# Layer norms of a hybrid encoder layer: gain and offset moved from GpSimd into two VectorE instructions

## The diff under test

Each norm becomes two VectorE instructions of three operands, scalar_tensor_tensor. `center` computes (h - mean) * g and needs no deviation; `spread` multiplies by the inverse deviation and adds b. The gain and offset passes of GpSimd are gone, and it keeps the deviation and the transfers. For "l1", `spread` is run twice from the centered block: in the merge into hbn, and by `residual_l1` at the start of the down phase's first half into htm. The loads of the norm constants are split into three pairs, of which the last two stand behind the first six weight loads.

```diff
--- before.py
+++ after.py
@@ -787,11 +787,27 @@
                 dve.wait_ge(*S.at(("bn1", tag, j, s)))
                 dve.bn_aggr(out=st_(tag, s, 12, 2, R), in_=st_(tag, s, 0, 12, R)).then_inc(*S.up("dve_stat", ("agg", tag, j, s)))
 
+            def center(j, tag, s, buf, gi):
+
+                R = size(j)[2]
+                if (tag, j, s) in (("in", -1, 0), ("l1", -1, 0), ("l2", 0, 0)):
+                    dve.wait_ge(*S.at(("landed", "lnbc", gi // 2)))
+                dve.wait_ge(*S.at(("agg", tag, j, s)))
+                dve.scalar_tensor_tensor(out=buf[0:R, :], in0=buf[0:R, :], scalar=st_(tag, s, 12, 1, R), in1=lnbc[gi][0:R, :],
+                                         op0=ALU.subtract, op1=ALU.mult).then_inc(*S.up("dve_centered", ("cen", tag, j, s)))
+
+            def spread(j, tag, s, buf, gi, out, sem, key):
+
+                R = size(j)[2]
+                dve.wait_ge(*S.at(("cen", tag, j, s)))
+                dve.wait_ge(*S.at(("rstd", tag, j, s)))
+                dve.scalar_tensor_tensor(out=out[0:R, :], in0=buf[0:R, :], scalar=st_(tag, s, 15, 1, R), in1=lnbc[gi + 1][0:R, :],
+                                         op0=ALU.mult, op1=ALU.add).then_inc(*S.up(sem, key))
+
             def normalize(j, tag, s, buf):
-                R = size(j)[2]
-                dve.wait_ge(*S.at(("rstd", tag, j, s)))
-                dve.tensor_scalar(out=buf[0:R, :], in0=buf[0:R, :], scalar1=st_(tag, s, 12, 1, R), scalar2=st_(tag, s, 15, 1, R),
-                                  op0=ALU.subtract, op1=ALU.mult).then_inc(*S.up("dve_normed", ("nrm", tag, j, s)))
+                gi = 0 if tag == "in" else 4
+                center(j, tag, s, buf, gi)
+                spread(j, tag, s, buf, gi, buf, "dve_normed", ("nrm", tag, j, s))
 
             def x_statistics(j, s):
                 before = (j - 1, s) if j >= 1 else ((-1, 0) if s == 0 and j == 0 else None)
@@ -802,7 +818,7 @@
 
             def x_cast(j, s):
                 R = size(j)[2]
-                dve.wait_ge(*S.at(("aff", "in", j, s)))
+                dve.wait_ge(*S.at(("nrm", "in", j, s)))
                 if j == 0 and s == 0:
                     dve.wait_ge(*S.at(("tr", "in", -1, 3)))
                 elif j >= 1:
@@ -937,18 +953,19 @@
                         dve.scalar_tensor_tensor(out=h, in0=h, scalar=2.0 * ALPHA, in1=ps[BK[("wo", j, s, half)]][0:R, :],
                                                  op0=ALU.mult, op1=ALU.add).then_inc(*S.up("dve_residual", ("res1", j, s, half)))
                         if half == 1:
-                            if j >= 0 and (j > 0 or s == 0):
+                            if j > 0:
                                 dve.wait_ge(*S.at(("nrm", "l1", j - 1, s)))
+                            elif j == 0 and s == 0:
+                                dve.wait_ge(*S.at(("hb", "l1", -1, 0)))
                             dve.wait_ge(*S.at(("res1", j, s, 1)))
                             statistics(j, "l1", s, htm[s])
                 for s in range(NS):
-                    normalize(j, "l1", s, htm[s])
-                    dve.wait_ge(*S.at(("nrm", "l1", j, s)))
-                    dve.tensor_tensor(out=htm[s][0:R, :], in0=htm[s][0:R, :], in1=lnbc[2][0:R, :], op=ALU.mult).then_inc(
-                        *S.up("dve_hb", ("affg", "l1", j, s)))
-                    dve.wait_ge(*S.at(("affg", "l1", j, s)))
-                    dve.tensor_tensor(out=hbn[s][0:R, :], in0=htm[s][0:R, :], in1=lnbc[3][0:R, :], op=ALU.add).then_inc(
-                        *S.up("dve_hb", ("hb", "l1", j, s)))
+                    center(j, "l1", s, htm[s], 2)
+                    spread(j, "l1", s, htm[s], 2, hbn[s], "dve_hb", ("hb", "l1", j, s))
+
+            def residual_l1(j):
+                for s in range(4):
+                    spread(j, "l1", s, htm[s], 2, htm[s], "dve_normed", ("nrm", "l1", j, s))
 
             def evacuate_l1(j):
                 Tt = size(j)[0]
@@ -994,7 +1011,8 @@
                             product(i, jc - 1)
                     elif tok[0] == "down" and tok[2] == 0 and tok[3] == 3 and tok[1] == 0:
                         product(i, NFC - 1)
-                        dve.wait_ge(*S.at(("aff", "l1", i, 3)))
+                        residual_l1(i)
+                        dve.wait_ge(*S.at(("nrm", "l1", i, 3)))
                     elif tok[0] == "down" and tok[2] == NFC - 1:
                         half, s = tok[1], tok[3]
                         dve.wait_ge(*S.at(("down", i, s, half)))
@@ -1087,20 +1105,10 @@
                 pool.tensor_tensor(out=st_(tag, s, 15, 1, R), in0=st_(tag, s, 14, 1, R), in1=expo[0:R, :], op=ALU.pow).then_inc(
                     *S.up("pool_stat", ("rstd", tag, j, s)))
 
-            def scale_shift(j, tag, s, h, gi):
-                R = size(j)[2]
-                pool.wait_ge(*S.at(("nrm", tag, j, s)))
-                pool.tensor_tensor(out=h[0:R, :], in0=h[0:R, :], in1=lnbc[gi][0:R, :], op=ALU.mult).then_inc(
-                    *S.up("pool_affine", ("affg", tag, j, s)))
-                pool.wait_ge(*S.at(("affg", tag, j, s)))
-                pool.tensor_tensor(out=h[0:R, :], in0=h[0:R, :], in1=lnbc[gi + 1][0:R, :], op=ALU.add).then_inc(
-                    *S.up("pool_affine", ("aff", tag, j, s)))
-
             def input_norm(j, s):
                 R = size(j)[2]
                 inverse_deviation(j, "in", s)
-                scale_shift(j, "in", s, xr[s % 2], 0)
-                pool.wait_ge(*S.at(("aff", "in", j, s)))
+                pool.wait_ge(*S.at(("nrm", "in", j, s)))
                 lo, hi = rows(j, s)
                 pool.dma_start(out=res_d[lo:hi, :], in_=xr[s % 2][0:R, :]).then_inc(*S.dma(f"residual_stored{s}", ("rstored", j, s)))
 
@@ -1116,21 +1124,13 @@
 
             def output_norm(i, s):
                 inverse_deviation(i, "l2", s)
-                scale_shift(i, "l2", s, htm[s], 4)
-                pool.wait_ge(*S.at(("aff", "l2", i, s)))
+                pool.wait_ge(*S.at(("nrm", "l2", i, s)))
                 pool.dma_start(out=out_d[i * T + s * 128:i * T + (s + 1) * 128, :], in_=htm[s][:, :]).then_inc(
                     *S.dma(f"out_stored{s}", ("stored", i, s)))
 
             def mixer_norm(j):
                 for s in range(size(j)[1]):
                     inverse_deviation(j, "l1", s)
-
-            def mixer_shift(j, s):
-                pool.wait_ge(*S.at(("hb", "l1", j, s)))
-                if s == 0:
-                    pool.wait_ge(*S.at(("glu", j, NFC - 1)))
-                pool.tensor_tensor(out=htm[s][:, :], in0=htm[s][:, :], in1=lnbc[3][:, :], op=ALU.add).then_inc(
-                    *S.up("pool_affine", ("aff", "l1", j, s)))
 
             def halo_sums(i, lo, hi):
 
@@ -1165,7 +1165,6 @@
             pool.dma_start(out=poolw[:], in_=poolw_d).then_inc(*S.dma("poolw_in", ("landed", "poolw")))
             cast_weights(0, 4)
             pool.wait_ge(*S.at(("half", 1)))
-            pool.wait_ge(*S.at(("landed", "lnbc")))
             input_norm(-1, 0)
             load_residual(-1, 0)
             for s in range(4):
@@ -1194,8 +1193,6 @@
                     store_keys(i + 1)
                 if i + 1 < NT:
                     halo_sums(i + 1, 0, NFC)
-                for s in range(4):
-                    mixer_shift(i, s)
                 if i + 2 < NT:
                     for s in range(4):
                         input_norm(i + 2, s)
@@ -1234,12 +1231,17 @@
                 sp.dma_start(out=kslots[sl][:, 1024:1024 + hi - lo], in_=kvv_d[h, :, lo:hi]).then_inc(
                     *S.dma(f"past_in{sl}", ("landed", key)))
 
-            for i in range(6):
-                sp.dma_start(out=lnbc[i][:], in_=lnbc_d[i]).then_inc(*S.dma("lnbc_in", ("landed", "lnbc")))
+            def load_norm(n):
+                for i in (2 * n, 2 * n + 1):
+                    sp.dma_start(out=lnbc[i][:], in_=lnbc_d[i]).then_inc(*S.dma(f"norm_in{n}", ("landed", "lnbc", n)))
+
+            load_norm(0)
             if table is None:
                 return
             for key in wfirst:
                 load_weights(key)
+            load_norm(1)
+            load_norm(2)
             for key in table[3]:
                 begins = kbegins[key] if key[1] == "kv" else wbegins[key]
                 for nxt in begins:
```

## What the kernel has to compute

```
def layer_norm(x, g, b):
    mu = jnp.mean(xf, axis=-1, keepdims=True)
    var = jnp.mean(jnp.square(xf - mu), axis=-1, keepdims=True)
    return ((xf - mu) * lax.rsqrt(var + EPS)).astype(x.dtype) * g + b
...
    h = layer_norm(h, ln_in_g, ln_in_b)
    for i in range(DEPTH):
        t = token_mixer(h, ...)
        h = layer_norm(ALPHA * h + t, ln1_g[i], ln1_b[i])
        f = conv_ffn(h, ...)
        h = layer_norm(ALPHA * h + f, ln2_g[i], ln2_b[i])
    return h[:, N_META:]
```

## Baseline

| | |
|---|---|
| median of 3 runs (lowest, highest) | 3128.47 us (3120.13, 3184.61) |
| the profiled execution, its own time | 3117.89 us |
| its span on the slowest core (the other seven 3096.2 to 3115.0) | 3116.3 us |
| busy share of PE, PEld, DVE, ACT, POOL | 77%, 32%, 62%, 46%, 20% |
| mean granted clock of TensorE | 0.920 |
| one undisturbed step of a merge on TensorE (from 2446.59 to 2451.77) | 5.18 us |
| front1 of a full tile, 80 matmuls | 19.34 us |
| HBM read, written | 401.43 MB, 77.92 MB |

### One profiled run, no edit

The page is one execution under the profiler, slowest core; times in us unless marked ns, Lnnn a source line. Parts: engine busy times, 40 slices in busy tenths (PEclk is TensorE's granted clock), DMA queues, the critical chain, the costliest instruction groups (busy, mean ns, idle before and its releaser), DMA issues.

```text
span 3116.3 us, 43294 instructions; the slowest of 8 cores (3096.2 to 3116.3 us)
## 1 busy us (share of the span) xinstructions
PE 2391.5 (77%) x11008; PEld 1011.5 (32%) x11008; DVE 1920.5 (62%) x2804; ACT 1440.0 (46%) x2911; POOL 628.0 (20%) x652
## 2 busy tenths in 40 slices
PE   0054468778877888798888988888898889898663
PEld 0021124333332333333333333333333334333221
DVE  1125337876787568756776578646775468524871
ACT  0024215532554346543666266753777348782230
POOL 2202201144004400332013400422012300103013
PEclk9996689989998999989999999999999999999897
DMA  8999873345333543444445433454444444344221
GB/s 161 147 213 174 134 161 104 115 130 192 122 100 113 173 152 117 119 146 165 131 110 164 174 125 111 136 164 147 137 118 136 151 150 126 108 109 158 92 85 57
DMA packets 131833, 422.77 MB, mean 136 GB/s; under 512 B 16000, under 2 KB 23424, under 8 KB 130736
## 3 DMA queue, kind: packets, MB, share of 16 engines
q1 hardware_dynamic: 103904, 303.87, 32.2%
q0 software_dynamic: 20320, 94.94, 14.4%
q10 hardware_dynamic: 7376, 21.19, 2.4%
HBM read 401.43 MB, written 77.92 MB: 154 GB/s over the span
## 4 chain that ended last, share of the span: by engine, by line
PE 35%; DVE 28%; DMA 12%; issue 11%; POOL 8%; ACT 4%; DVEq 1%; another core or an unknown queue 0%; SPq 0%; ACTq 0%; POOLq 0%
PE ps L307 11%; PE ps L515 7%; DVE sb_cv L969 7%; DVE sb_cv L966 7%; PE ps L417 5%; PE ps L435 5%; DMA sb_wslot<-wtb 4%; PE ps L499 4%; DVE sb_rec L903 3%; DVE sb_cv L979 3%; POOL sb_htm L1096 2%; POOL sb_htm L1093 2%; PE ps L475 2%; DMA sb_kslot<-kvv 2%; DMA sb_xr<-x 2%
## 5 line engine op out<-in xcount | busy, mean ns | idle before, releaser
L499 PE MATMUL ps<-sb_hTh,sb_wslot 128*128 128x512 bf16 x2816 | 775.4, 392 | 73.7 <-DVE sb_cv L969 57.4
L664 ACT ACTIVATE sb_pt<-ps 128x512 bf16<-128x512 f32 (+5 forms) x1224 | 676.4, 560 | 311.5 <-PE ps L417 275.5
L515 PE MATMUL ps<-sb_wslot,sb_arena 128*128 128x512 bf16 x1408 | 493.3, 391 | 82.1 <-DVE sb_htm L1002 50.7
L307 PE MATMUL ps<-sb_hTx,sb_wslot 128*128 128x512 bf16 (+2 forms) x1872 | 427.2, 379 | 121.7 <-DMA sb_wslot<-wtb 92.8
L499 PEld LDWEIGHTS ps<-sb_hTh,sb_wslot 128*128 128x128 bf16 x2816 | 271.6, 100 | 430.9 <-issue 160.9
L709 ACT ACTIVATE sb_cv<-ps,sb_consts 128x512 f32<-128x512 f32 x352 | 274.6, 780 | 277.0 <-DVE sb_arena L985 233.2
L417 PE MATMUL ps<-sb_qa,sb_kslot 96*128 96x512 bf16 x896 | 349.6, 390 | 63.0 <-ACT sb_pt L664 42.7
L435 PE MATMUL ps<-sb_pt,sb_kslot 128*128 128x512 bf16 x896 | 349.6, 390 | 0.0
L903 DVE RECIPROCAL sb_rec<-ps 64x512 f32<-64x512 f32 (+1 forms) x72 | 217.0, 3014 | 181.5 <-PE ps L435 178.4
L966 DVE SCALAR_TENSOR_TENSOR sb_cv<-ps,sb_consts,sb_cv 128x511 f32<-128x511 f32 x352 | 262.6, 746 | 78.0 <-ACT sb_cv L709 77.2
L307 PEld LDWEIGHTS ps<-sb_hTx,sb_wslot 128*128 128x128 bf16 (+1 forms) x1872 | 177.1, 104 | 349.9 <-issue 183.2
(11 more groups left out here) (107 smaller groups left out, 2831.8 us busy)
## 6 DMA issues: line engine op xcount, KB each, us to landing
sb_wslot<-wtb SPq DMA_DIRECT2D x454, 512.0 KB, 4.2
wtb<-wts POOLq DMA_DIRECT2D x54, 512.0 KB, 29.3
sb_kslot<-kvv SPq DMA_DIRECT2D x96, 256.0 KB, 4.8
sb_kslot<-kvk SPq DMA_DIRECT2D x96, 192.0 KB, 3.6
sb_xr<-x ACTq DMA_DIRECT2D x32, 512.0 KB, 6.1
res<-sb_xr POOLq DMA_DIRECT2D x32, 512.0 KB, 4.9
sb_htm<-res POOLq DMA_DIRECT2D x32, 512.0 KB, 7.0
out<-sb_htm POOLq DMA_DIRECT2D x32, 512.0 KB, 4.4
```

What stands on the lines that cost most here:

```text
L307: ins = pe.matmul(ps[b][0:lhsT(i).shape[1], 0:Tt], lhsT=lhsT(i), rhs=rhs(i), start=i == 0, stop=i == n - 1)
L499: ins = pe.matmul(ps[b][:, :], lhsT=wu[:, kc * 256 + br * 128:kc * 256 + (br + 1) * 128], rhs=hTh[:, kc * T:(kc + 1) * T], start=kc == 0, ...
L515: ins = pe.matmul(ps[b][:, :], lhsT=arena[:, kc * T + s * 128:kc * T + (s + 1) * 128], rhs=wd[:, (kc % 4) * 512:(kc % 4 + 1) * 512], start ...
L664: act.activation(out=p[0:M, n0:Tt], in_=ps[2 + k % 2][0:M, n0:Tt], func=AF.Exp, scale=ATTN_SCALE).then_inc(*S.up("act_exped", sig))
```

## Forecast, written ahead of the run

No one engine bounds it: TensorE, VectorE and GpSimd take turns, with DMA setting the first 440 us. 49 + 21 + 3 + 17 + 13 = 103 us off 3117.9 gives 3015; forecast 3000 to 3033, wider range 2985 to 3050.

## On the chip

Run time went down by 3.3%.

The changed kernel takes 3038.78 us in the median of its four runs (3011.67 to 3219.15), the kernel before 3125.33 in the same comparison (3120.13 to 3184.61). The ratio is 0.9665 with a 95% interval of 0.9623 to 0.9707; repeated later it was 0.9682 (0.9618 to 0.9746). Against the forecast of 3015 that is 11 us more, inside the range.

The account below looks back on a forecast made before the run.

Parts of the forecast that it names:

- Merges: Seven merges, where VectorE interleaves gate products with the previous tile's output norm: 49 us less, bounds 38 and 50.4.
- the followed lag: In merges, VectorE falls 3 us behind TensorE over m = 1 to 3; closest at m = 4, 1 us to spare.
- the first rival: Slow adds in merges and down phases are not GpSimd's doing: 3046 us in all; chance 0.08.
- the slower one: In merges, GpSimd's output issues and deviations hold up the new two-input instructions, 4.7 us each: 3204 us; chance 0.03.
- The price of 1.28 us: Time taken for each center and spread on VectorE; not under 1.22, above 1.5 twice the 512-wide row.
- the last tile's L1 norm: No input projection hides this norm in the last tile; its four blocks get 3 us shorter.
- Down phases: VectorE reaches the change of halves earlier; gains 9, 9, 3, then nothing: 21 us, bounds 5 and 40.
- the floor of 4.5: TensorE's stop at the change of halves that the late x transfer leaves in down phases: 4.5 us.
- then nothing: Down phases after the first three gain 0 us.
- a sign against it: The prediction is wrong if the changed kernel's down phases lengthen; no size given.
- Tail: From the last tile's first output norm to the last output's issue: 13.7 us instead of 30.6, 17 less, 14 to 20.
- Start: First 440 us, set by DMA: GpSimd's dropped wait for all constants and shorter norms win 13 us, bounds 0 and 30.

Follow-up runs that it names:

- only_l2: The kernel before with center and spread for the output norm alone, constants loaded and waited for as in the changed kernel; 0.9742 of the time before.
- gp_passes: The changed kernel with useless 128x992 multiplications on GpSimd, in input norms from tile 2 on and in merges; median 3105.91 us, kernel before 3114.62.
- undo_in: The changed kernel with the input norm as before (gain and offset on GpSimd), L1 and output norm as changed; 0.969 of the time before.
- before3: The kernel before with three buffers for past keys and values instead of two; 0.993 of the time before.
- after3: The changed kernel with three buffers for past keys and values instead of two; 0.9555 of the time before.
- x_early: The changed kernel with x loads for blocks 2 and 3 earlier, block 2's statistics and norm later, last tile's deviations before its stores; 0.9588 of before.
- kslot3: The kernel x_early with a third buffer for past keys and values; 0.9457 of the time before, median 2959.59 us.

## Looking back

### Why the prediction held, point by point

- **Merges**, 49 forecast: 51.0 in the table. The z groups are 5.18 us apart through all steps, as the followed lag said, and only_l2 shows that the whole of it comes with the output norm alone. The prediction told the loss as a wait for the deviation, with slow adds beside it. gp_passes shows that contention by itself can cost as much, though mostly through instructions that the kernel before doesn't have, so the share of each in the 51 us is open. It does remove the first rival (the adds are slow again), and center and spread at 1.27 and 1.28 us remove the slower one. The price of 1.28 us was right. The prediction calls 806 against 1225 ns an agreement with twice the rate; the ratio is 1.5, and no term of the sum used it. The input projection behind the merge became shorter too, a consequence that the sum didn't have (8.8 us with wo and L1, of which 2.9 are the last tile's L1 norm, 3 forecast).
- **Down phases**, 21 forecast (9, 9 and 3): phases 0 to 2 gave 9.5, 9.0 and 5.1. The stop that was left in period 0 is 8.08 us, not 5.5, and 5.94, 4.89 and 4.14 in periods 1 to 3 for the floor of 4.5. The transfer of x is this floor in periods 3 and 4, where VectorE waits for it 3.25 of 4.14 and 4.64 of 4.84 us; in period 1 it is only 0.69 of 5.94, and there the size of the floor was met by chance. only_l2 and undo_in divide the 23.5 us: 13.4 for L1, 7.9 for the input norm, 2.2 for the output norm.
- **The step that failed** is "then nothing" for the late down phases. Phases 4 to 6 became 10.7 us longer in the medians of the cores, 6.7 in their mean, of which some 5 recur. The prediction had named a lengthening as a sign against it, yet had no term for the waits for kslot. before3 and after3 show that these are all of it. Why they grow with the input norm on VectorE is open.
- **Tail**, 17 forecast with 13.7 us of length: 16.8, and 14.0. Its cadence of 3.58 us is store, deviation and spread in turn, and with the deviations ahead of the stores the end is 2.9 us shorter, as expected of x_early.
- **Start**, 13 forecast: 11.1, and 7.1 in the repetition. The size was near, the reason not: neither the dropped wait nor the shorter norms was needed for it, as either alone gives the same.
- **Sum**: 103 forecast, 107 in the median core, 92 in the slowest. The five terms forecast come to 105.3 us. Three that the sum doesn't have, 5.9 us from wo on (without the last L1 norm), 5.4 in the up phases and -9.6 in down phases 3 to 6, leave 1.7 together; that they cancel is luck. The 11 us by which the time missed 3015 are the wider spread of the cores, 42.1 us from fastest to slowest for 20.1 before. Part of it is this execution (22.8 in the repetition, whose slowest core takes 3014.4), and part can be the kslot waits (23.5 in after3): in down phases 4 and 6 they run from 2.1 to 9.4 and 2.3 to 11.8 us over the cores, while in kslot3 the lengths of these phases agree within 1.3 us over the cores.

### What to carry to other kernels

A wide element pass on GpSimd that nobody waits for can still cost more than it relieves, if VectorE runs instructions with two SBUF inputs meanwhile (104 such passes cost 67 us here): put a price on it by what VectorE does beside it. When an experiment brings a loss back, look whether it does so through the same instructions; gp_passes had the size of the old loss and mostly not its place. And when a stage does not answer to an edit, look whether a transfer with too few buffers stands in its way; the third buffer is worth 19 us in down phases 3 to 6 of the kernel before and 25 to 29 in those of the changed one.

### What the runs showed of the hardware

- Beside a GpSimd pass of two tensors a VectorE instruction with two SBUF inputs of 1024 columns goes from 1.28 to 3.10 us and a 525-wide add from 0.705 to 2.375 in the mean. One with an input from PSUM (0.68 us) and the batch statistics (0.67) stay as they are; I had not expected the line to be that sharp. The Trainium skill's rule (GPSIMD Engine Reference, Key points) names the two SBUF inputs, and the trace agrees.
- The two engines take turns in gp_passes. Taken singly, the first two passes above run from 2449.49 to 2451.83 and from 2451.98 to 2455.12 us. The center that starts inside the first, at 2450.50, ends 1.09 us after it; the second pass ends 2.20 us after this center; the spread that starts inside it, at 2453.10, ends 1.08 us after it. Each ends about its own length (1.28, and 2.3 for a pass) after the other.
- GpSimd pays too. The pass of 992 columns that meets the spread takes 3.14 us, the one ahead of it 2.34, and epsilon's addition to one column in the changed kernel, 0.22 to 0.24 us in the tail, averages 569 ns over the program, 0.92 in the 50 of them that overlap in part with a VectorE instruction of two SBUF inputs:

```profile
L1102 POOL TENSOR_SCALAR sb_stat<-sb_stat 128x1 f32<-128x1 f32 x96 | 54.6, 569 | 1081.9 <-DVE sb_stat L788 1081.0
```
- Waits for the past values, with one buffer too few, differ by up to 9.5 us from core to core and lie apart from execution to execution; phase 6 without them agrees within 0.1 us (126.6 on all eight cores of before3 and after3), while phases 4 and 5 still differ by 3.1 to 5.4 us there.
